# Eighteen scan slots over four head pairs: six in each of the first three, none in the last

## The chip, the cores and the metric

The kernel runs on one core of one Trainium2 chip. The metric is device time in microseconds (us) of one execution. TensorE (PE in the profile) does the matrix products, VectorE (DVE) and ScalarE (ACT) move and transform data, GpSimd (POOL) does element-wise work between SBUF tiles, and SyncE (SP) issues the DMAs.

## The reference, cut to what matters

One layer of a streaming encoder is computed for a prompt of 1024 tokens and a sample of 64 tokens with 2048 cached keys. The two head groups in the middle are what this case is about: latent attention with 8 heads, and an RWKV-7 scan with 8 heads. Both read one input projection; their outputs meet again in one output projection.

```python
# attention, per block of queries: softmax over latent and rotary scores
s = (einsum('bqhc,bkc->bhqk', q_lat, ckv) + einsum('bqhr,bkr->bhqk', q_rope, krope)) * SM_SCALE
p = softmax(where(mask, s, -inf));  o = einsum('bhqk,bkc->bqhc', p, ckv)
# scan, one token after another
sa = einsum('bhvk,bhk->bhv', S, -kk_t)
S  = S * w_t + sa * (kk_t * a_t) + v_t * k_t
y  = einsum('bhvk,bhk->bhv', S, r_t)
```

A token of the prompt attends to all tokens up to the end of its own chunk of 64; the sample attends to the cache and to itself. The scan starts from zero for the prompt and from a given state for the sample.

## The kernel before, in words

The two head groups are computed in one stage, interleaved by hand, in which TensorE takes one instruction stream in a fixed order. Ahead of it lie the input projection and the norms, behind it the output norm of the scan, the output projection and the feed-forward part.

**Attention.** The heads go in four pairs (`PAIRS`, index `hp`). A pair is a list of units made by `pair_units`: keys (7 units; the first pair makes its own, and every pair but the last makes those of the next pair at its end), queries (6), values of the keys (7, called value), and then the softmax part over 17 jobs. A job is a chunk of 64 queries for both heads; the prompt's jobs go from the longest (job 15, 1024 keys) to the shortest (job 0, 64 keys), and the sample is job 16, put in the middle with its scores in 4 parts. Per job the units are scores (TensorE, line 1884), a row maximum (VectorE, 1447 or 1440), exp (ScalarE, 1063), norm, which is a reciprocal and a scaling (VectorE, 1465 and 1466), one or more turns (transposes of the probabilities, TensorE, 1896, copied out of PSUM by ScalarE, 1075), values (TensorE, 1911), and per block of jobs an out (VectorE, 1472). Two PSUM halves hold scores and one bank holds the transposes, so scores x waits for exp x-2, and a turn waits for the copy of the turn in front of it.

**Scan.** The scan goes in 18 slots (`SLOTS`), one for each of the 17 chunks (16 of the prompt, one of the sample) and a short last one. A slot s prepares the triangular system of chunk s and inverts it by levels, and finishes chunk s-1 with the state (right side, solve, state and y). On TensorE it has 13 steps (`SLOT_UNITS`), in `slot_tensor`: products (1766), turns (1773, 1775), then level_x (1788) and level_t (1796, 1799) in turn, with right_side (1808, 1810), solve (1819) and state_and_y (1827 to 1833) in between. Between the steps lie a masking by VectorE (1370), copies by ScalarE (958, 992 to 995), additions by VectorE (1388) and level products by GpSimd (749). The last slot has 4 steps.

**Order.** `interleave` puts the steps of a pair's slots evenly between the pair's units, by their counts and not by their durations; VectorE, ScalarE and TensorE each run it with the same lists, so all three queues have the same order. The counts of units that are spread over are 107 in the first pair, 100 in the middle ones, 93 in the last. The slots of the pairs are 0 to 4, 5 to 8, 9 to 12 and 13 to 17. The two middle pairs are one loop body, run twice with the pair index in a register. GpSimd runs all slots in a loop of its own that knows nothing of the pairs.

**SyncE.** For each slot `slot_moves` waits until the inputs of the next chunk were used, loads the chunk after that (line 603), and stores the y of the chunk before (624). Once a pair, in its second slot, it waits for the pair's last value unit and loads the projection weights `aw` of the next pair (629). After the last slot it stores the states (644, 647), waits for the last out and for the last stores, and loads all of y back (653), for which TensorE waits with the first product of the output norm (1995).

Of the kernel before, what the change touches and what calls it, by code (L numbers as in the profile page):

```python
# [30 lines left out]
PAIRS = HEADS // 2  # L31
# [36 lines left out]
PROMPT_JOBS = list(reversed(range(TP // C)))  # L68
# [30 lines left out]
def pair_units(first, last):  # L99

    units = [("keys", l, 0) for l in range(len(K_CHUNKS)) if first]
    units += [("query", l, 0) for l in range(2 * len(CH))] + [("value", g, 0) for g in range(len(V_GROUPS))]
    next_keys = [("keys", l, 1) for l in range(len(K_CHUNKS)) if not last]
    scored, out, before = 0, None, None
    blocks = OUT_BLOCKS

    def scores(count):
        nonlocal scored
        new = range(scored, min(scored + count, N_SCORES))
        scored += len(new)  # L110
        units.extend(("scores", x, 0) for x in new)
        if not new and next_keys:
            units.append(next_keys.pop(0))
        return [("exp", x, 0) for x in new]

    units += scores(2) + [("norm", JOB_ORDER[0], 0)]
    for i, job in enumerate(JOB_ORDER):
        groups = [x for x, turn in enumerate(TURNS) if turn[0] == job]
        for x in groups:
            units.append(("turn", x, 0))  # L120
            if out is not None:
                units.append(("out", out, 0))
                out = None
            if x == groups[0]:
                if i + 1 < JOBS:
                    units.append(("norm", JOB_ORDER[i + 1], 0))
                exps = [] if job == SAMPLE_JOB else scores(2 if i < SAMPLE_PARTS else 1)
            if x == groups[-1]:
                units += exps
            if before is not None:  # L130
                units.append(("values", before, 0))
                if TURNS[before][0] != job and any(TURNS[before][0] == x[-1] for x in blocks):
                    out = TURNS[before][0]
            before = x
    return units + [("values", before, 0), ("out", JOB_ORDER[-1], 0)] + next_keys


FIRST_UNITS, MID_UNITS, LAST_UNITS = pair_units(True, False), pair_units(False, False), pair_units(False, True)


def unit_counts(units):

    return [int(kind not in ("exp", "norm", "out")) for kind, _, _ in units]


SLOTS = TP // C + 2
# [35 lines left out]
def build(nc, d):  # L182
    with ExitStack() as ctx:
        def sem(name):
            return ctx.enter_context(nc.semaphore(name))
# [138 lines left out]
        state_in, state_ready = sem("state_in"), sem("state_ready")  # L324
# [171 lines left out]
        def slots(emit, numbers, first=0):  # L496

            return (unit for x in numbers for unit in emit(first + x, x % 2))

        def slot_units(numbers):  # L500
            return sum(SLOT_UNITS if x < SLOTS - 1 else LAST_SLOT_UNITS for x in numbers)
# [5 lines left out]
        def interleave(one, costs, other, steps_other):  # L507


            done, work = 0, 0  # L510
            for cost in costs:
                next(one)
                work += cost
                while done * sum(costs) < work * steps_other:
                    next(other)
                    done += 1
            assert next(one, None) is None and next(other, None) is None

        FIRST_SLOTS, MID_SLOTS, LAST_SLOTS = range(0, 5), range(1, 5), range(SLOTS - 5, SLOTS)

        block = ctx.enter_context(nc.Block())

# [2 lines left out]
        def _(sp):  # L525
# [100 lines left out]
            def slot_moves(s, x, hp, aw_at):  # L626
                if x == aw_at:
                    sp.wait_ge(vp_mm, 7 * hp + 7)
                    sp.dma_start(aw[:, :], d["att_w"][hp + 1, :, :]).then_inc(aw_in, 16)
                if not isinstance(s, int) or s + 3 <= CHUNKS:  # L630
                    next_load(s + 1, (x + 1) % 2)
                if not isinstance(s, int) or s >= 1:
                    store_y(s - 1, (x - 1) % 2)

            next_load(0, 0)
            for x in FIRST_SLOTS:
                slot_moves(x, x, 0, 1)
            with sp.Fori(1, PAIRS - 1) as hp:
                for x in MID_SLOTS:
                    slot_moves(4 * hp + x, x, hp, 2)  # L640
            for x in LAST_SLOTS[:-1]:
                slot_moves(x, x, PAIRS - 1, None)
            sp.wait_ge(c_sev, CHUNKS + 1)
            sp.dma_start(d["wkv"][0, :, :], state[0][:, :, :].rearrange("p a b -> p (a b)")).then_inc(state_out, 16)
            store_y(CHUNKS, 0)
# [128 lines left out]
        def _(act):  # L774
            step = Steps(act, s_step)
# [244 lines left out]
            def attend_scalar(hp, units):  # L1020
                for kind, x, ahead in units:
                    if kind == "keys":
                        put_keys(x, hp + ahead)
                    elif kind == "query":
                        put_query(x, hp)
                    elif kind == "value":
                        put_value(x, hp)
                    elif kind == "exp":
                        exponentials(x, hp)
                    elif kind == "turn":  # L1030
                        put_probs(x, hp)
                    yield
# [42 lines left out]
                nc.scalar.copy(pt[:, x % RING, 0:P * (t1 - t0)], ps[:, 4, 0:P * (t1 - t0)]).then_inc(t_ev, 1)  # L1075

            prepare_scalar(0, 0)
            interleave(attend_scalar(0, FIRST_UNITS), unit_counts(FIRST_UNITS), slots(slot_scalar, FIRST_SLOTS), slot_units(FIRST_SLOTS))
            with step.loop(range(1, PAIRS - 1), 4 * 3) as hp:
                interleave(attend_scalar(hp, MID_UNITS), unit_counts(MID_UNITS), slots(slot_scalar, MID_SLOTS, 4 * hp), slot_units(MID_SLOTS))  # L1080
            interleave(attend_scalar(PAIRS - 1, LAST_UNITS), unit_counts(LAST_UNITS), slots(slot_scalar, LAST_SLOTS), slot_units(LAST_SLOTS))


            def y_squares(j):
# [112 lines left out]
        def _(dve):  # L1197
            step = Steps(dve, v_step)
# [290 lines left out]
            def attend_vector(hp, units):  # L1489
                for kind, x, ahead in units:  # L1490
                    if kind == "keys":
                        put_keys(x, hp + ahead)
                    elif kind == "query":
                        put_query(x, hp)
                    elif kind == "scores":
                        job_max(x, hp)
                    elif kind == "norm":
                        job_norm(x, hp)
                    elif kind == "out":
                        put_out(x, hp)  # L1500
                    yield
# [1 line left out]
            dve.wait_ge(state_ready, 4)  # L1503
            prepare_sums(0, 0)
            prepare_rows(0, 0)
            interleave(attend_vector(0, FIRST_UNITS), unit_counts(FIRST_UNITS), slots(slot_vector, FIRST_SLOTS), slot_units(FIRST_SLOTS))
            with step.loop(range(1, PAIRS - 1), 12 + len(PROMPT_JOBS) + 4 + 4 * 8) as hp:
                interleave(attend_vector(hp, MID_UNITS), unit_counts(MID_UNITS), slots(slot_vector, MID_SLOTS, 4 * hp), slot_units(MID_SLOTS))
            dve.wait_ge(state_in, 16)
            interleave(attend_vector(PAIRS - 1, LAST_UNITS), unit_counts(LAST_UNITS), slots(slot_vector, LAST_SLOTS), slot_units(LAST_SLOTS))  # L1510


            dve.wait_ge(y_back, 16 * KR)
# [146 lines left out]
        def _(pe):  # L1660
# [303 lines left out]
            def attend_tensor(hp, units):  # L1964
                for kind, x, ahead in units:
                    if kind == "keys":
                        keys(x, hp + ahead)
                    elif kind == "query":
                        query(x, hp)
                    elif kind == "value":  # L1970
                        value(x, hp)
                    elif kind == "scores":
                        scores(x, hp)
                    elif kind == "turn":
                        turn(x, hp)
                    elif kind == "values":
                        values(x, hp)
                    yield

            pe.wait_ge(state_ready, 4)  # L1980
            interleave(attend_tensor(0, FIRST_UNITS), unit_counts(FIRST_UNITS), slots(slot_tensor, FIRST_SLOTS), slot_units(FIRST_SLOTS))
            with pe.Fori(1, PAIRS - 1) as hp:
                interleave(attend_tensor(hp, MID_UNITS), unit_counts(MID_UNITS), slots(slot_tensor, MID_SLOTS, 4 * hp), slot_units(MID_SLOTS))
            pe.wait_ge(state_in, 16)
            interleave(attend_tensor(PAIRS - 1, LAST_UNITS), unit_counts(LAST_UNITS), slots(slot_tensor, LAST_SLOTS), slot_units(LAST_SLOTS))


            pe.wait_ge(y_back, 16 * KR)
# [189 lines left out]
```

## Time and profile before

| what | value |
|---|---|
| median of 3 runs | 2198.28 us (2195.06 to 2204.36) |
| the profiled execution, its own time | 2200.16 us |
| its span, first to last instruction | 2198.4 us |
| mean granted TensorE clock | 0.943 |
| TensorE busy | 1894.6 us (86%) |
| VectorE, ScalarE, GpSimd busy | 46%, 29%, 9% |
| the interleaved stage, by the first keys and the last values unit | 461.3 to 1105.6 us |

The span counts from the first to the last instruction of the core, and 1.76 us of the execution's own time lie around it. Times in rows are counted from the start of the span. In the rows of a timeline a row with xN merges N neighbouring instructions, and square brackets give the idle time of that engine ahead of it with what ended it; "issue" means that the profile names nothing. A float32 matmul shows as two records.

### The profile page before, as it was taken

To read this page: it belongs to the slowest core of one execution; us is meant where nothing else is said; L and a number is where in the kernel's file an instruction comes from. 1 tells how busy PE (TensorE), PEld (TensorE's weight loads), DVE (VectorE), ACT (ScalarE), POOL (GpSimd) and SP (SyncE) were. 2 spreads that over 40 slices of the span, in tenths; PEclk is the share of its full clock that TensorE was granted. 3 is DMA by queue.
4 is the path that set the end of the run, shared out by engine and by line. 5 is a ranking of instruction groups with operands and counts; after the bars stand their busy time and mean duration, and the time that the engine had idled before them with its cause. 6 is when DMAs were issued, how large, how long until landed. Compare 5 with 4: busy or idle time off the path is not lost. (4 is left out here: it accounts for less than half of the span.)

```text
span 2198.4 us, 41294 instructions
## 1 busy us (share of the span) xinstructions
PE 1894.6 (86%) x17130; PEld 1654.5 (75%) x17130; DVE 1003.5 (46%) x1523; ACT 628.0 (29%) x1209; POOL 206.9 (9%) x285
## 2 busy tenths in 40 slices
PE   5999975259999999998942985999999999999996
PEld 3999953127766766766722974999999999999995
DVE  3675453734454554445546138243334233423347
ACT  4423243023434434434422225212111211121114
POOL 0000000022332232422400000000000000000000
PEclk8999997679999999999975998999999999999998
DMA  8344107530110100100042102111101101110122
GB/s 303 124 155 133 57 10 190 144 119 28 36 35 31 36 20 31 36 19 21 10 146 93 56 32 88 39 58 49 46 23 58 48 22 47 58 49 22 47 111 82
DMA packets 108760, 148.94 MB, mean 68 GB/s; under 512 B 66385, under 2 KB 81361, under 8 KB 108145
## 3 DMA queue, kind: packets, MB, share of 16 engines
q1 hardware_dynamic: 108592, 146.46, 20.7%
q8 instruction: 135, 2.21, 0.4%
q14 instruction: 33, 0.26, 0.0%
HBM read 115.95 MB, written 30.50 MB: 67 GB/s over the span
## 5 line engine op out<-in xcount | busy, mean ns | idle before, releaser
L403 PE MATMUL ps<-hhi,whi 128*128 128x364 f32 (+1 forms) x1728 | 571.4, 331 | 82.4 <-DVE wlo L396 48.0
L403 PE MATMUL ps<-hlo,whi 128*128 128x364 f32 (+1 forms) x1728 | 571.0, 330 | 0.0
L403 PE MATMUL ps<-hhi,wlo 128*128 128x364 f32 (+1 forms) x1728 | 570.7, 330 | 0.0
L403 PEld LDWEIGHTS ps<-hhi,whi 128*128 128x128 f32 x1728 | 327.5, 190 | 84.5 <-issue 68.8
L403 PEld LDWEIGHTS ps<-hhi,wlo 128*128 128x128 f32 x1728 | 327.4, 189 | 0.0
L403 PEld LDWEIGHTS ps<-hlo,whi 128*128 128x128 f32 x1728 | 327.3, 189 | 0.0
L396 DVE TENSOR_TENSOR wlo<-wraw,whi 128x1024 fp32r<-128x1024 f32 x74 | 90.5, 1224 | 407.6 <-ACT whi L392 405.6
L749 POOL TENSOR_TENSOR nlev<-gm,con 64x256 f32<-64x256 f32 x204 | 156.5, 767 | 230.7 <-DVE gm L1370 216.7
L1608 DVE TENSOR_TENSOR acc<-acc,ps 128x364 f32<-128x364 f32 (+1 forms) x240 | 126.7, 532 | 101.7 <-PE ps L2024 101.7
L2024 PE MATMUL ps<-ahi,dhi 128*128 128x364 f32 (+1 forms) x480 | 158.5, 330 | 2.4 <-DVE acc L1608 2.4
L2024 PE MATMUL ps<-alo,dhi 128*128 128x364 f32 (+1 forms) x480 | 157.5, 328 | 0.0
L2024 PE MATMUL ps<-ahi,dlo 128*128 128x364 f32 (+1 forms) x480 | 157.3, 328 | 0.0
L1149 ACT ACTIVATE sil<-ps 128x364 f32<-128x364 f32 (+1 forms) x66 | 30.1, 471 | 359.9 <-PE ps L403 359.9
L1388 DVE TENSOR_TENSOR tt<-tt,ps 128x512 f32<-128x512 f32 (+1 forms) x85 | 53.9, 634 | 147.9 <-PE ps L1799 121.8
L445 PE MATMUL ps<-sq,con 128*128 128x364 f32 (+1 forms) x192 | 71.2, 531 | 31.1 <-ACT sq L432 30.9
L1884 PE MATMUL ps<-kt,qt 96*64 96x512 f32 (+8 forms) x512 | 92.8, 481 | 2.9 <-ACT vt L1048 2.9
L2024 PEld LDWEIGHTS ps<-ahi,dhi 128*128 128x128 f32 x480 | 90.1, 188 | 5.8 <-DVE acc L1608 5.6
L2024 PEld LDWEIGHTS ps<-alo,dhi 128*128 128x128 f32 x480 | 90.3, 188 | 0.0
L2024 PEld LDWEIGHTS ps<-ahi,dlo 128*128 128x128 f32 x480 | 90.1, 188 | 0.0
L392 ACT CAST whi<-wraw 128x1024 fp32r<-128x1024 f32 x74 | 77.0, 1044 | 44.2 <-DMA wraw<-in_w_tiles 44.2
L1075 ACT COPY pt<-ps 128x384 f32<-128x384 f32 (+3 forms) x120 | 57.2, 477 | 104.0 <-PE ps L1896 102.5
L445 PEld LDWEIGHTS ps<-sq,con 128*128 128x128 f32 x192 | 40.9, 218 | 58.8 <-issue 42.6
(216 smaller groups left out, 2559.7 us busy)
## 6 DMA issues: line engine op xcount, KB each, us to landing
wraw<-in_w_tiles SPq DMA_DIRECT2D x72, 512.0 KB, 3.6
late<-in_ada_t SPq DMA_DIRECT2D x32, 512.0 KB, 3.5
ci<-scan SPq DMA_DIRECT2D x17, 768.0 KB, 4.5
draw<-in_w_down SPq DMA_DIRECT2D x20, 512.0 KB, 3.5
slab<-in_ada_w SPq DMA_DIRECT2D x4, 2048.0 KB, 19.2
scan<-mix SPq DMA_DIRECT2D x12, 512.0 KB, 4.3
x<-in_x_t SPq DMA_DIRECT2D x4, 1456.0 KB, 10.6
x<-x_mid SPq DMA_DIRECT2D x1, 4352.0 KB, 13.2
```

Source lines behind the costliest of these rows:

```text
L392: nc.scalar.copy(whi[u][:, :, :], wraw[u][:, :, :]).then_inc(w_hi, 1)
L396: nc.vector.tensor_tensor(wlo[u][:, :, :], wraw[u][:, :, :], whi[u][:, :, :].bitcast(F32), ALU.subtract).then_inc(w_lo, 1)
L403: mm = nc.tensor.matmul(ps[:, 3 * u + c, 0:n], w[u][:, k, :], x[:, k, a:a + n], start=(k == 0 and w is whi and x is hhi), stop=(k == KD - ...
L445: mm = nc.tensor.matmul(ps[:, 6 + q % 2, 0:n], ones, sqbuf[piece % 2][:, i - 4 * j, 0:n], start=(i == 0), stop=(i == k - 1))
L749: nc.gpsimd.tensor_tensor(nlev[r, l, :, :], gm[u][r, e, :, 0:C], lv, ALU.mult).then_inc(c_lev, 1)
L1075: nc.scalar.copy(pt[:, x % RING, 0:P * (t1 - t0)], ps[:, 4, 0:P * (t1 - t0)]).then_inc(t_ev, 1)
L1149: nc.scalar.activation(sil[c][:, 0:n], ps[:, c, 0:n], ACT.Silu).then_inc(sil_ready, 1)
L1388: nc.vector.tensor_tensor(t2, t2, ps[:, WB, 0:n * PAIRS * C], ALU.add).then_inc(c_tev, 1)
L1608: nc.vector.tensor_tensor(acc[:, k, a:a + n], acc[:, k, a:a + n], ps[:, 6 + x % 2, 0:n], ALU.add).then_inc(d_added, 1)
L1884: mm = nc.tensor.matmul(ps[64 * e:64 * e + 64, 2 * (x % 2) + b, 0:n], qt[e][0:96, q0:q0 + C], kt[e][0:96, k0:k0 + n], start=True, stop=True)
L2024: mm = nc.tensor.matmul(ps[:, 6 + x % 2, 0:n], w[u][:, P * k:P * k + P], y[:, slot + u, a:a + n], start=(u == 0 and w is dhi and y is ahi) ...
```

## The change

The slots of the four pairs become 0 to 5, 6 to 11, 12 to 17 and none. All four pairs are written out for VectorE, ScalarE, TensorE and SyncE, so the loop over the two middle pairs, and its register arithmetic in waits and addresses, is gone on these engines. The wait for the sample's starting state moves from the fourth pair to the third. SyncE loads `aw` in the third slot of each of the first three pairs. GpSimd's program stays as it is.

```diff
-        FIRST_SLOTS, MID_SLOTS, LAST_SLOTS = range(0, 5), range(1, 5), range(SLOTS - 5, SLOTS)
+        PAIR_SLOTS = [range(0, 6), range(6, 12), range(12, SLOTS), range(0)]
+        PAIR_UNITS = [FIRST_UNITS, MID_UNITS, MID_UNITS, LAST_UNITS]
...
             next_load(0, 0)
-            for x in FIRST_SLOTS:
-                slot_moves(x, x, 0, 1)
-            with sp.Fori(1, PAIRS - 1) as hp:
-                for x in MID_SLOTS:
-                    slot_moves(4 * hp + x, x, hp, 2)
-            for x in LAST_SLOTS[:-1]:
-                slot_moves(x, x, PAIRS - 1, None)
+            for hp in range(PAIRS - 1):
+                for i, x in enumerate(PAIR_SLOTS[hp]):
+                    if x == SLOTS - 1:
+                        break
+                    slot_moves(x, x, hp, x if i == 2 else None)
...
-            interleave(attend_vector(0, FIRST_UNITS), unit_counts(FIRST_UNITS), slots(slot_vector, FIRST_SLOTS), slot_units(FIRST_SLOTS))
-            with step.loop(range(1, PAIRS - 1), 12 + len(PROMPT_JOBS) + 4 + 4 * 8) as hp:
-                interleave(attend_vector(hp, MID_UNITS), unit_counts(MID_UNITS), slots(slot_vector, MID_SLOTS, 4 * hp), slot_units(MID_SLOTS))
-            dve.wait_ge(state_in, 16)
-            interleave(attend_vector(PAIRS - 1, LAST_UNITS), unit_counts(LAST_UNITS), slots(slot_vector, LAST_SLOTS), slot_units(LAST_SLOTS))
+            for hp in range(PAIRS):
+                if hp == 2:
+                    dve.wait_ge(state_in, 16)
+                interleave(attend_vector(hp, PAIR_UNITS[hp]), unit_counts(PAIR_UNITS[hp]), slots(slot_vector, PAIR_SLOTS[hp]), slot_units(PAIR_SLOTS[hp]))
...
             pe.wait_ge(state_ready, 4)
-            interleave(attend_tensor(0, FIRST_UNITS), unit_counts(FIRST_UNITS), slots(slot_tensor, FIRST_SLOTS), slot_units(FIRST_SLOTS))
-            with pe.Fori(1, PAIRS - 1) as hp:
-                interleave(attend_tensor(hp, MID_UNITS), unit_counts(MID_UNITS), slots(slot_tensor, MID_SLOTS, 4 * hp), slot_units(MID_SLOTS))
-            pe.wait_ge(state_in, 16)
-            interleave(attend_tensor(PAIRS - 1, LAST_UNITS), unit_counts(LAST_UNITS), slots(slot_tensor, LAST_SLOTS), slot_units(LAST_SLOTS))
+            for hp in range(PAIRS):
+                if hp == 2:
+                    pe.wait_ge(state_in, 16)
+                interleave(attend_tensor(hp, PAIR_UNITS[hp]), unit_counts(PAIR_UNITS[hp]), slots(slot_tensor, PAIR_SLOTS[hp]), slot_units(PAIR_SLOTS[hp]))
```

ScalarE has the same three interleave calls, without the wait for the state, and gets the same loop written out.

## Rows read from the trace of the kernel before

**Rows 1.** The page: the chain that ended last, shares of the span by engine.
```profile
PE 36%; DVE 3%; issue 1%; DVEq 0%
```

**Rows 2.** Windows: bounds, length; PE, PEld, DVE, ACT, POOL busy (instructions); clock, DMA.
```profile
483.60:646.95 163.35, 152.11 (x2517) 110.66 (x2515) 82.18 (x180) 62.48 (x157) 47.50 (x66) 0.98 0.11 34
646.95:801.60 154.65, 143.75 (x2339) 103.86 (x2336) 76.98 (x169) 61.76 (x152) 46.42 (x64) 0.99 0.10 31
801.60:954.53 152.93, 143.90 (x2337) 104.64 (x2339) 74.97 (x167) 60.61 (x150) 46.92 (x64) 0.99 0.10 31
954.53:1105.60 151.07, 139.28 (x2379) 103.84 (x2375) 74.79 (x155) 57.98 (x146) 46.03 (x64) 0.98 0.04 12
```

**Rows 3.** Waits of PE in the stage: waited-for engine, us in total, times, longest.
```profile
PE ps L1911 <- issue: 12.9, 13, 2.0
PE ps L1896 <- DVE pr L1466: 9.5, 4, 3.2
PE ps L1788 <- ACT vz L995: 4.0, 6, 1.0
PE ps L1884 <- ACT vt L1048: 2.9, 4, 1.0
PE ps L1796 <- ACT xt L958: 2.8, 5, 0.9
...
PE ps L1944 <- issue: 1.6, 1, 1.6
```

**Rows 4.** Timeline of PE late in the first pair: start, us, instructions.
```profile
611.00 0.68 PE L1788 MATMUL ps<-tt,nlev 64*64 64x64 f32 x16
611.62 0.55 PE L1896 MATMUL ps<-con,pr 128*128 128x128 f32 x3
...
614.50 1.71 PE L1766 MATMUL ps<-ar,bk 64*128 64x128 f32 x16
```

**Rows 5.** Timeline of DVE and ACT at the softmax start of the second pair.
```profile
682.77 1.23 DVE L1447 TENSOR_REDUCE sm<-ps 128x1 f32<-128x1024 f32 x1 [3.72 <-PE ps L1884]
...
683.47 0.37 ACT L958 COPY xt<-ps 128x256 f32<-128x256 f32 x1 [3.03 <-PE ps L1788]
...
684.11 1.11 ACT L1063 ACTIVATE pr<-ps,sm 128x1024 f32<-128x1024 f32 x1
685.13 0.19 ACT L1063 ACTIVATION_READ_ACCUMULATOR pr<-ps,sm 128x1 f32 x1
685.15 1.16 DVE L1447 TENSOR_REDUCE sm<-ps 128x1 f32<-128x960 f32 x1 [0.41 <-PE ps L1884]
...
686.42 0.75 DVE L1466 TENSOR_SCALAR pr<-pr,sm 128x1024 f32<-128x1024 f32 x1
...
688.30 0.59 ACT L1075 COPY pt<-ps 128x512 f32<-128x512 f32 x1 [0.80 <-PE ps L1896]
...
690.21 0.69 DVE L1388 TENSOR_TENSOR tt<-tt,ps 128x512 f32<-128x512 f32 x1 [3.04 <-PE ps L1799]
```

**Rows 6.** Timeline of DVE and ACT, the same operations for a short job.
```profile
1089.19 0.42 DVE L1447 TENSOR_REDUCE sm<-ps 128x1 f32<-128x256 f32 x1 [0.69 <-PE ps L1884]
...
1089.65 0.47 ACT L1063 ACTIVATE pr<-ps,sm 128x256 f32<-128x256 f32 x1 [0.40 <-DVE sm L1447]
...
1091.93 0.35 DVE L1466 TENSOR_SCALAR pr<-pr,sm 128x256 f32<-128x256 f32 x1
```

**Rows 7.** Timeline at the end of the stage: last store, last out, first reload.
```profile
1105.05 0.33 SPq L624 DMA_DIRECT2D y_chunks<-yb  x1
...
1105.65 0.29 DVE L1472 COPY oatt<-ps 128x128 f32<-128x128 f32 x1 [0.75 <-PE ps L1911]
1106.80 6.96 SPq L653 DMA_DIRECT2D yt<-y_chunks  x4
```

**Rows 8.** Windows, columns as in Rows 2: two stretches with many idle gaps.
```profile
989.00:1009.00 20.00, 16.83 (x177) 9.12 (x178) 9.80 (x17) 7.16 (x16) 1.45 (x2) 0.83 0.14 47
1128.00:1147.00 19.00, 12.49 (x36) 6.34 (x36) 12.95 (x10) 8.83 (x14) 0.00 (x0) 1.00 0.17 71
```

More of the change, by code:

```diff
@@ L1077, in _ @@
             prepare_scalar(0, 0)
[L1078 to L1081, printed above, removed]
+            for hp in range(PAIRS):
+                interleave(attend_scalar(hp, PAIR_UNITS[hp]), unit_counts(PAIR_UNITS[hp]), slots(slot_scalar, PAIR_SLOTS[hp]), slot_units(PAIR_SLOTS[hp]))
             def y_squares(j):
@@ L1980, in _ @@
             pe.wait_ge(state_ready, 4)
-            interleave(attend_tensor(0, FIRST_UNITS), unit_counts(FIRST_UNITS), slots(slot_tensor, FIRST_SLOTS), slot_units(FIRST_SLOTS))
-            with pe.Fori(1, PAIRS - 1) as hp:
-                interleave(attend_tensor(hp, MID_UNITS), unit_counts(MID_UNITS), slots(slot_tensor, MID_SLOTS, 4 * hp), slot_units(MID_SLOTS))
-            pe.wait_ge(state_in, 16)
-            interleave(attend_tensor(PAIRS - 1, LAST_UNITS), unit_counts(LAST_UNITS), slots(slot_tensor, LAST_SLOTS), slot_units(LAST_SLOTS))
+            for hp in range(PAIRS):
+                if hp == 2:
+                    pe.wait_ge(state_in, 16)
+                interleave(attend_tensor(hp, PAIR_UNITS[hp]), unit_counts(PAIR_UNITS[hp]), slots(slot_tensor, PAIR_SLOTS[hp]), slot_units(PAIR_SLOTS[hp]))
             pe.wait_ge(y_back, 16 * KR)
```

## The prediction

> **What bounds the kernel now.** The chain that ended last is read first, and it stops short of the place of the change: its shares add up to two fifths of the span [rows 1], so it reaches back to about 1320 us, behind the end of the interleaved stage at 1105.6. So the stage is read by windows, one for each pair, cut at the first query of each. TensorE is busy 152.11 of 163.35 us, 143.75 of 154.65, 143.90 of 152.93 and 139.28 of 151.07 us, at a granted clock of 0.98 or 0.99; the next one, VectorE, for about half of each [rows 2]. So TensorE's order is the bound, and its products are the same before and after. What can change is its idle time: 11.24 + 10.90 + 9.03 + 11.79 = 43.0 us over the four pairs.
>
> The waits of TensorE say who makes it [rows 3]. Attention makes 26.9 us: 12.9 ahead of values (line 1911), 9.5 ahead of the first turn of each pair, 2.9 ahead of the first scores and 1.6 ahead of one query. The other 16.1 us stand ahead of scan steps, such as 4.0 us for the copies of v and 2.8 us for those of the level products. By the code's order the softmax parts of the four pairs held about 13.5 slots' worth of steps; the rest lay beside keys, queries and value units, whose long products cover the scan's waits. So a slot in a softmax part costs 16.1 / 13.5 = 1.2 us of idle time.
>
> **The change part by part.**
>
> *The price of a slot, for the lengths of the pairs.* A group of 16 small products takes 0.62 us from start to start, and the products step 1.71 us [rows 4]. A slot has 21 such groups and two of turns; some overlap the next, so I take 0.58 us for one: 23 x 0.58 + 1.7 = 15.0 us. That work only moves. The first pair gets one slot more, the second two more, the third 18 us more (slot 17 has only three and a half us), and the fourth loses four slots and the short one, 63 us.
>
> *The fourth pair without scan.* Its work on TensorE is 139.28 - 63 = 76 us. Its idle time must be walked through, since no row shows attention alone.
> First turn: maximum 1.23, exp 1.11 + 0.19, the second maximum 1.16 ahead of the scaling on VectorE's queue, then reciprocal and scaling 0.9 [rows 5]. From the end of the first scores that is 1.23 + 0.5 (until the second scores are done) + 1.16 + 0.9 and hops of 0.05 to 0.1 us: the turn comes 2.35 us after the second scores. The four pairs waited 2.4 us each on average [rows 3], so this wait neither needs nor loses the scan's cover.
> Long jobs: scores may not start before ScalarE has copied the last turn (0.59) and done an exp (1.0 + 0.19) [rows 5], 2.0 us with hops; a values and a turn unit of some 0.6 us each (0.55 for three transposes [rows 4]) lie in front. 0.75 us a job, four jobs: 3.0.
> Sample: six turns, each behind the copy of the one before, 0.15 us each, and 0.5 at its entry: 1.4.
> Short jobs: maximum 0.42, exp 0.47 + 0.19, reciprocal 0.15, scaling 0.35 [rows 6] and hops, 2.0 us, against 1.7 us of other units: 0.3 for each of eight jobs, 2.4.
> With 0.8 for the rest the pair idles 10 us, against 11.79 now; by these sums it lasts 76 + 10 = 86 us. Bounds: 8 (no gap at long jobs beyond half of this) and 14 (hops twice as long).
>
> *The first three pairs with denser scan.* About 13.7 slots fall into softmax parts, hardly more than before, but two gaps out of three between scan steps now hold one attention unit of about 0.5 us, where the middle pairs had two. A level product needs ScalarE's copy (0.37 us, 0.5 with hops) and the next one VectorE's addition (0.69, 0.9 with hops) [rows 5]: a single unit covers the first and leaves up to 0.4 us of the second, and ahead of the first level half a us of the copies of v stays bare, as it does now (4.0 us in 6 waits [rows 3]). Walking the slot with the most single units I find 1.9 us; a slot like those of now costs 1.2. I take 1.5, as the other slots have longer units between: 13.7 x 1.5 = 20.6 us. Bounds: 0.85 (the two middle pairs alone) and 2.5 (each gap bare, and queues on VectorE, whose share rises as its work is denser too).
> Attention's waits in these pairs: (26.9 - 1.6) / 4 = 6.3 a pair; about 1.1 goes, since the out copy no longer queues behind the scan's state update on VectorE: 5.2 x 3 = 15.6. Bounds 4 and 6.3 a pair.
>
> *The loop written out.* The one jump back on TensorE shows as 1.6 us of idle time ahead of a query [rows 3], and it goes; it is not in the 15.6. Nothing is priced for longer code: the first and the fourth pair are written out now and idle no more than the middle ones [rows 2]. The Trainium skill, Advanced Engine Details and Errata, Control Flow Timing, gives about 0.1 us for a compare and branch. The row has 1.6 us, so more than the branch is in it; by the page the forecast would be 1.5 us later, an estimate from its figure.
>
> *Moved queues.* SyncE's y stores and both states leave some 80 us earlier, its queue is free after that, and a pure fourth pair asks it for nothing. Its wait for the value units ahead of `aw` now comes in the third slot of six, when they are long done, so the chunk load and the y store queued behind it lose nothing; the loads stay two slots, over 40 us, ahead of their use. If that cover went, a chunk load would cost its few us once a pair. GpSimd's order is untouched. The wait for the sample's state is for a load issued before the stage.
>
> *The end of the stage.* The reload of y starts at 1106.80, 0.86 us after the last out copy ends (1105.65 + 0.29), because the last y store left at 1105.05 [rows 7]. After the change only the copy is waited for: 0.7 us gained; the 13 us of reload behind it stay.
>
> **The sum.** After: 20.6 + 15.6 + 10 = 46.2 us of idle time, against 43.0: +3.2; less 0.7 at the end: +2.5. The profiled execution took 2200.16 us itself, so 2202.7; the median of the runs shown lies 1.9 us lower, which makes 2201.
>
> **The rivals.**
> *Scan-bound pairs* (slower). The scan's own chain sets the pace in the dense pairs, 2.5 us a slot: 34 + 15.6 + 10 = 60, +17, less 0.7: 2214 on the median's scale. For it: the first pair, with five slots, idles more than the third with four [rows 2]. Against: the engines behind that chain are half idle.
> *Better filled* (the other side: faster). More scan steps lie between attention units, and the dense pairs pay 0.85 a slot as the middle pairs do now, 4 us for attention, and the fourth pair 8: 11.6 + 12 + 8 = 32, -11, less 0.7: 2186. It decides below 32 us of idle time. For it: of the middle pairs' idle time most is attention's. Against: the first turn's 2.4 us stay in every pair.
> *A slower clock in the fourth pair*. Its 60 us of softmax have 10 us of gaps. One 20 us stretch with gaps runs at 0.83 now, but a stretch with 6.5 us of gaps in 19 ran at 1.00 [rows 8], so gaps alone do not decide. At 0.83 the 50 us of products take 10 us more: 2211. The Trainium skill, TensorE: Matmul & The Clock Gate, section A second HAM failure mode: psum-queue depth-cycling, says that frequent short idles between groups make the clock swing between its two levels, which would bring about this rival; the trace agrees in one of the two stretches only.
>
> **How the numbers follow.** Forecast 0.50, scan-bound 0.18, better filled 0.19, clock 0.13. The forecast's own range is 2193 to 2210, by the bounds of the slot price that lie nearest and of the fourth pair. With both signs outside, the range reaches from 2187 to 2216. 0.5%, 11 us, is about what a measurement of this kernel can tell from no change: below 2187 lie 0.12 of better filled and 0.03 of the forecast's low edge, above 2209 lie 0.15 of scan-bound, 0.07 of the clock case and 0.06 of the forecast's upper edge. Faster 0.15, same 0.57, slower 0.28.
>
> **What would show it.** First query to next first query should be near 179, 185 and 174 us, and the fourth pair 86 us; idle time on TensorE near 12 us in each of the first three and 10 in the fourth. Gaps ahead of line 1788 and 1796 should grow, that ahead of the query of the third pair should be gone, and the reload should follow the last out by 0.2 us. The prediction is wrong if the fourth pair takes over 95 us, if gaps ahead of scan steps exceed 30 us, or if the stages outside change.

## The result and the profile after

The changed kernel takes 2223.01 us (median of three, 2218.18 to 2228.45) against 2198.28. The ratio is 1.0105, 95% interval 1.0064 to 1.0146: about 1% slower, 24.7 us by the medians, outside the predicted range of 2187 to 2216. The profiled execution is the longest of the three: 2228.45 us, span 2226.7, mean granted clock 0.933, against 2198.4 and 0.943. So its stages must explain 28.3 us.

Windows of the changed kernel, cut at the first query of each pair, columns as in [rows 2]:

```profile
487.44:669.12 181.68, 167.82 (x2861) 123.28 (x2859) 90.09 (x199) 69.08 (x173) 58.74 (x82) 0.98 0.11 36
669.12:870.14 201.02, 184.74 (x3059) 138.18 (x3057) 95.73 (x206) 71.70 (x181) 69.07 (x96) 0.93 0.10 33
870.14:1045.59 175.45, 163.23 (x2796) 121.22 (x2794) 86.23 (x181) 67.10 (x167) 57.66 (x80) 0.99 0.06 20
1045.59:1128.70 83.11, 75.55 (x843) 49.64 (x839) 38.63 (x85) 35.13 (x85) 0.00 (x0) 0.96 0.02 5
```

Three pairs lie within 3 us of the forecast 179, 174 and 86. The second was to take 185 and takes 201, and its clock is 0.93. All four last 641.3 us, 19.3 more than in [rows 2].

The waits of TensorE in the four pairs (what was waited for: us in total, times, longest) show where the idle time now stands. The line numbers of one statement differ by a few from kernel to kernel: 1784 here is 1788 before.

```profile
PE ps L1892 <- DVE pr L1463: 10.9, 8, 2.7
PE ps L1784 <- issue: 9.7, 17, 2.0
PE ps L1907 <- issue: 7.0, 8, 1.6
PE ps L1784 <- ACT vz L994: 6.5, 10, 1.2
PE ps L1769 <- DVE gm L1367: 3.8, 7, 0.6
PE ps L1792 <- ACT xt L957: 2.9, 9, 0.7
```

Against [rows 3], waits ahead of values fell from 12.9 to 7.0 us and the query's 1.6 us are gone; those ahead of scan steps grew, most of all at the level products (line 1784). Added up from TensorE's timeline, the gaps of the four pairs are 48.1 us against 42.0 (the windows, which also count gaps under 0.15 us, say 49.9 against 43.0): 25.3 against 15.2 at scan steps, 22.8 against 26.9 at attention steps.

Idle time is a third of the 19.3 us. For the clock, each window of 4 us in the pairs is multiplied by one minus its granted clock: 22.2 us are lost in this way after, 10.2 before. Length less gaps less this loss is 571.0 us after and 569.8 before: the same work. So the pairs' 19.2 us (by the timeline) are **6.0 of idle time, 12.0 of clock** and 1.2 of rest, before rounding.

Outside the pairs: the first query starts 3.8 us later (487.44 against 483.60), from the last values to the first feed-forward product 249.7 us pass instead of 252.6, and the feed-forward part up to its last product takes 830.6 instead of 822.5. 19.2 + 3.8 - 2.9 + 8.1 = 28.2. Of the 3.8 us, 2.6 are there at the first keys already (463.95 against 461.31) and are not counted to the change: the first keys started anywhere from 459.2 to 464.9 us in the twelve profiles of the table below. The other 1.2 us belong to it: with six slots one more level product, 16 instructions, stands ahead of the first query, and from the first keys to the first query all kernels with six slots take 23.2 to 23.6 us, the others 22.3 to 22.6. The 8.1 us was in no part of the prediction; by the clock, 11.1 us are lost in that part after and 4.3 before.

Where the largest new wait comes from, in the timeline of TensorE and VectorE in the second pair (start, us, instructions, idle before):

```profile
773.48 0.57 PE L1907 MATMUL ps<-pt,vt 128*64 128x64 f32 x12
776.07 1.12 PE L1784 MATMUL ps<-tt,nlev 64*64 64x64 f32 x16 [2.02 <-issue]
...
771.42 1.71 DVE L1458 TENSOR_SCALAR spr<-spr,sm 128x528 f32<-128x528 f32 x4
773.05 0.75 DVE L1444 TENSOR_REDUCE sm<-ps 128x1 f32<-128x576 f32 x1
773.72 0.41 DVE L1356 TENSOR_TENSOR ar<-ci,pinc 128x256 f32<-128x256 f32 x1
774.05 0.42 DVE L1357 TENSOR_TENSOR ar<-ci,pinc 128x256 f32<-128x256 f32 x1
774.38 0.41 DVE L1358 TENSOR_TENSOR bk<-ci,pneg 64x256 f32<-64x256 f32 x1
774.82 0.42 DVE L1359 TENSOR_TENSOR bk<-ci,pneg 64x256 f32<-64x256 f32 x1
775.28 0.69 DVE L1385 TENSOR_TENSOR tt<-tt,ps 128x512 f32<-128x512 f32 x1
```

The view writes "issue" at 776.07, but the level product waits for the addition of line 1385, which ends at 775.97. That addition stands on VectorE's queue behind the sample job's normalisation (1458), a maximum, and the four products that prepare the next slot (`prepare_rows`, 1356 to 1359). In the same timeline sixteen small products take 1.12 us from here on and not 0.68. Windows of the same pair say the same:

```profile
711.00:722.00 11.00, 9.33 (x55) 5.69 (x56) 5.07 (x9) 2.17 (x5) 1.45 (x2) 0.66 0.01 1
776.00:794.00 18.00, 16.06 (x167) 13.59 (x169) 3.54 (x8) 3.67 (x9) 8.53 (x12) 0.53 0.16 52
```

The first stretch lies at the 2.66 us wait of the pair's first turn, the second behind the 2.02 us wait. 0.53 is nearly all of it at 1.2 GHz.

The end of the stage, from the timeline after (TensorE, VectorE, SyncE):

```profile
1127.92 0.76 PE L1907 MATMUL ps<-pt,vt 128*64 128x64 f32 x8
1128.72 0.29 DVE L1469 COPY oatt<-ps 128x128 f32<-128x128 f32 x1 [0.90 <-PE ps L1907]
1129.04 7.05 SPq L652 DMA_DIRECT2D yt<-y_chunks  x4
1141.33 3.68 PE L1990 MATMUL ps<-yt,con 128*128 128x364 f32 x6 [12.65 <-DMA yt<-y_chunks]
```

The reload now starts right behind the last out copy (1128.72 + 0.29), not 0.86 us behind it as in [rows 7].

### The profile page after: what moved, and what is told of

Same layout as the page of the kernel before. It is cut to its first block and busy times, and to the rows that moved or that the text cites. A ratio compares the mean times of both kernels' runs of the same rounds, so it can differ in the third digit from the quotient of the medians.

```text
span 2226.7 us, 40546 instructions
## 1 busy us (share of the span) xinstructions
PE 1916.1 (86%) x17130; PEld 1670.5 (75%) x17130; DVE 1006.1 (45%) x1523; ACT 627.6 (28%) x1209; POOL 205.4 (9%) x285
## 6 DMA issues: line engine op xcount, KB each, us to landing
x<-x_mid SPq DMA_DIRECT2D x1, 4352.0 KB, 13.6
```

## The experiments

Ten runs followed, one of them (e1) without an edit. "Gaps" and "lost" are the idle time and the clock loss of the four pairs as defined above, "feed-forward" runs from its first product to TensorE's last; these columns are from one profiled execution each, in us. Ratios are to the kernel before as it was timed beside each run. One profile is one draw: e6, whose edit lies behind the pairs, has pairs 2.9 us shorter than before, with 3.4 us less lost to the clock.

| kernel | median us | ratio, 95% interval | pairs | gaps | lost | feed-forward |
|---|---|---|---|---|---|---|
| before | 2198.28 | 1 | 622.0 | 42.0 | 10.2 | 822.5 |
| changed | 2223.01 | 1.0105 (1.0064 to 1.0146) | 641.2 | 48.1 | 22.2 | 830.6 |
| e1 changed again | 2225.32 | 1.0105 (1.0083 to 1.0128) | 637.5 | 48.8 | 17.0 | 831.4 |
| e2 written out, old slots | 2205.29 | 1.0023 (1.0010 to 1.0035) | 622.1 | 40.2 | 13.6 | 830.3 |
| e3 rows later | 2219.28 | 1.0085 (1.0065 to 1.0104) | 631.6 | 48.2 | 10.2 | 830.4 |
| e4 filled | 2208.81 | 1.0040 (1.0023 to 1.0057) | 630.7 | 46.0 | 6.8 | 821.0 |
| e5 shifted | 2217.80 | 1.0087 (1.0065 to 1.0109) | 642.6 | 49.1 | 22.2 | 823.6 |
| e6 before, shifted | 2200.00 | 1.0010 (0.9995 to 1.0024) | 619.1 | 42.8 | 6.8 | 824.2 |
| e7 before, filled | 2194.92 | 0.9984 (0.9970 to 0.9997) | 618.9 | 37.8 | 6.8 | 824.0 |
| e8 slots 5, 5, 5, 3 | 2205.36 | 1.0022 (1.0006 to 1.0039) | 617.3 | 39.1 | 10.3 | 830.7 |
| e9 5, 5, 5, 3 filled | 2187.99 | 0.9949 (0.9935 to 0.9962) | 608.2 | 33.9 | 0.0 | 826.6 |
| e10 changed, both mends | 2206.77 | 1.0041 (1.0027 to 1.0054) | 627.4 | 43.5 | 5.1 | 822.3 |

**e1, the changed kernel once more** (no edit).

> The changed kernel once more. Three theories of its 24.7 us. Order theory: steps of the six-slot second pair fall on the same stretch of VectorE as the short job's normalisation, TensorE stands still for 2.0 us at 776.07, and behind this and the 2.66 us wait of the first turn the granted clock is 0.5 to 0.7 for a while; it is in the written order, so it comes back in every execution: 2215 to 2228 us, the second pair again 198 to 203 us long, with a stretch at clock 0.5 behind the same stall. Chance theory (which stretches lose their clock differs from run to run): the stall comes back, the half clock behind it need not, second pair 187 to 203 us, time 2205 to 2228. Density theory (six slots in a pair leave no room, every slot waits 1.9 us instead of 1.2): 2215 to 2228, and the idle time is spread evenly over slots 6 to 11.

The 2.0 us wait came back, at 771.84, and the second pair lasted 196.9 us, just under the order theory's band and inside the chance theory's. The gaps are not spread evenly, as they would be by the density theory: at scan steps slots 6 to 11 have 0.0, 1.0, 4.0, 1.0, 2.3 and 3.4 us. Windows of e1: the pair, the first turn, the level product:

```profile
669.20:866.10 196.90, 180.06 (x3059) 135.20 (x3057) 95.75 (x206) 71.62 (x181) 69.18 (x96) 0.96 0.11 34
713.00:724.00 11.00, 10.63 (x150) 7.78 (x150) 6.54 (x11) 5.09 (x12) 5.21 (x7) 1.00 0.01 1
772.00:790.00 18.00, 15.91 (x167) 13.40 (x165) 3.54 (x8) 3.67 (x9) 9.14 (x13) 0.53 0.18 52
```

The same 2.66 us wait ahead of the first turn cost no clock here (1.00 behind it, 0.66 in the other profile), while behind the 2.0 us wait the clock fell again. So the waits belong to the order, and the fall of the clock behind the first turn is partly chance. Behind the 2.0 us wait it fell in all four profiles that have this wait (changed, e1, e4, e5), for 8.5, 8.5, 5.1 and 8.5 us.

**e2, the pairs written out, the slots as before.**

```
-        PAIR_SLOTS = [range(0, 6), range(6, 12), range(12, SLOTS), range(0)]
+        PAIR_SLOTS = [range(0, 5), range(5, 9), range(9, 13), range(13, SLOTS)]
```

The `aw` load goes back to a pair's second slot, the wait for the sample's state to the fourth pair.

> Pairs written out as in the changed kernel, but the slots as before (5, 4, 4, 5). Order theory and density theory: as before less the 1.58 us gap ahead of the third pair's query: 2194 to 2202 us, pairs of 163, 155, 151 and 151 us. Code theory (the middle pairs as straight code make every engine fetch more and issue later): 2208 to 2223, with more gaps that the waits put down to issue, in the two middle pairs above all.

The pairs are as long as before (622.1 us; the query's gap is gone, and 3.4 us more are lost to the clock), and yet the kernel is 0.23% slower. It lies in the feed-forward part: 830.3 us instead of 822.5, in code that no edit touches. None of the theories had that: 2205.29 us lies between their bands, and the code theory, which expected longer code to cost time, looked for it in the pairs.

**e3, one VectorE step later in slot 8.**

```
-                if more:
+                if more and s != 8:
                     prepare_rows(s + 1, 1 - u)
...
                     invert_level(s, u, l)
+                    if s == 8 and l == 4:
+                        prepare_rows(s + 1, 1 - u)
                     yield
```

> The changed kernel with one VectorE step moved: in slot 8 the four products that prepare the next slot (1.66 us) stand behind the addition of inversion level 4 and no longer ahead of it. Order theory: the 2.02 us stall at 776.07 shrinks below 0.7 us, the stretch at half clock behind it (776 to 793, some 8 us lost) goes, second pair 191 to 195 us, time 6 to 10 us under the changed kernel: 2211 to 2217. Density theory: the wait is passed on to the next scan step, second pair 199 to 202, time 2220 to 2224. Chance theory: the stall goes, and the clock is lost elsewhere: between the two.

Timeline of e3 at the same place, VectorE, then TensorE:

```profile
766.46 1.71 DVE L1460 TENSOR_SCALAR spr<-spr,sm 128x528 f32<-128x528 f32 x4
768.08 0.75 DVE L1446 TENSOR_REDUCE sm<-ps 128x1 f32<-128x576 f32 x1
768.75 0.68 DVE L1385 TENSOR_TENSOR tt<-tt,ps 128x512 f32<-128x512 f32 x1
769.34 0.42 DVE L1356 TENSOR_TENSOR ar<-ci,pinc 128x256 f32<-128x256 f32 x1
...
769.53 0.68 PE L1786 MATMUL ps<-tt,nlev 64*64 64x64 f32 x16 [0.43 <-issue]
```

The wait is 0.43 us, the groups behind it take 0.68 us, and the granted clock of the 18 us around it is 1.00. The second pair lasts 194.2 us, inside the order theory's band, with gaps of 48.2 us in the four pairs as before the edit and 5.1 us lost in this pair instead of 8.5 to 15.4: the time saved is clock, not idle time, since what was taken from this wait came back at others (24.1 us at scan steps and 24.1 at attention steps, for 25.3 and 22.8). By the medians the gain is 3.7 us against the first run of the changed kernel and 6.0 against e1, of an expected 6 to 10. The median of 2219.28 lies 2.3 us above the order theory's band, where the chance theory put it; all five executions (2216.35 to 2222.11) lie under all four of e1 (2222.55 to 2226.20), and the profiled one is the fastest of the five.

**e4, the first turn's wait filled.** In `turn`, ahead of the wait:

```
+                if x == 0:
+                    for _ in range(10):
+                        nc.tensor.transpose(ps[:, 4, 0:P], ident, ident)
                 pe.wait_ge(p_norm, N_NORMS * hp + P_END[job])
```

> The changed kernel with ten 128x128 transposes of the identity, results unused, ahead of the wait of each pair's first turn, so that TensorE is not idle for the whole of the 2.66, 2.66, 2.18 and 2.32 us there (ten are 1.6 us at full clock by the rows of the turns, 2.8 us at half). Order theory with the clock as the price: the half-clock stretches behind the first turns (527, 712, 1074; some 12 us lost in all) shrink, the stall at 776 stays: 2211 to 2218 us. Density theory: the work fills idle time only, 2222 to 2226. If the half clock comes from something other than the stall: 2222 to 2226 as well, with the clock behind the first turns as low as before.

Timeline of e4 at the first turn of the second pair:

```profile
704.84 1.31 PE L1889 MATMUL ps<-con 128*128 128x128 f32 x10
707.57 0.63 PE L1895 MATMUL ps<-con,pr 128*128 128x128 f32 x4 [1.42 <-DVE pr L1463]
```

TensorE is busy for 1.31 of the 2.7 us, and the clock behind all four first turns stays at 1.00. The stall of 2.02 us at the level product is still there, with 5.1 us lost behind it. The kernel is faster than the changed one by 14 us, more than expected: in the profile the pairs are 10.5 us shorter, and the feed-forward part, 821.0 us, 9.6 us.

**e5 and e6, the code behind the pairs moved.** The same edit in the changed kernel and in the kernel before, where TensorE waits for the reloaded y:

```
+            for _ in range(80):
+                pe.sem_inc(waited, 1)
             pe.wait_ge(y_back, 16 * KR)
```

> The changed kernel with 80 semaphore increments added on TensorE's queue behind the last pair, where it waits for the reloaded y, so that the code of the feed-forward loop lies elsewhere. Placement theory (the feed-forward part is 831 us instead of 822 because behind its loop's jumps a second gap of 0.8 to 1.4 us appears and the clock falls, and this hangs on where the code lies): the part is 821 to 824 us, the second gaps go, time 2212 to 2219; or it stays at 831 if this shift meets the same layout. Rival (the longer part has to do with what the pairs leave behind, or is chance): 830 to 832, time 2220 to 2228. Pairs in both: 637 to 642 us.

> The kernel before with the same 80 semaphore increments at the same place. Placement theory: its feed-forward part can lose its good place: 822 to 831 us, time 2198 to 2208. Rival: 822 us, time 2196 to 2201. The pairs stay at 622 us in both.

Windows of the feed-forward part, of the kernel before, the changed one and e5:

```profile
1358.20:2180.66 822.46, 811.62 (x4799) 801.78 (x4800) 303.15 (x477) 155.05 (x242) 7.38 (x1) 0.99 0.14 47
```

```profile
1378.36:2208.95 830.59, 817.49 (x4799) 806.23 (x4800) 303.36 (x477) 155.05 (x242) 7.38 (x1) 0.99 0.14 47
```

```profile
1378.27:2201.82 823.55, 812.47 (x4799) 802.63 (x4800) 303.44 (x477) 155.03 (x242) 7.39 (x1) 0.99 0.14 47
```

The same instructions take 8.1 us more, and 80 increments ahead of them take 7.0 us back. That is as the placement theory says; the pairs of e5, 642.6 us, are 0.6 us over what was expected. The place is the loop over groups. TensorE's timeline where its body first starts, in the same three kernels:

```profile
1628.32 0.43 PE L403 MATMUL ps<-hhi,whi 128*128 128x364 f32 x1 [2.86 <-issue]
```

```profile
1648.59 0.43 PE L403 MATMUL ps<-hhi,whi 128*128 128x364 f32 x1 [3.00 <-issue]
...
1651.37 0.67 PE L403 MATMUL ps<-hhi,wlo 128*128 128x364 f32 x1 [0.92 <-issue]
1651.84 0.50 PE L403 MATMUL ps<-hhi,whi 128*128 128x364 f32 x1
```

```profile
1647.43 0.43 PE L403 MATMUL ps<-hhi,whi 128*128 128x364 f32 x1 [2.61 <-issue]
```

A start of the body leaves a gap of 2.4 to 3.1 us in all profiles, but for the second of the three starts of e4, which has none. In the changed kernel, and in e1, e2, e3 and e8, a second gap of 0.6 to 1.4 us ends some 3 us behind two of the three starts (none over 0.4 us in the seven other profiles), and the part loses 11 to 13 us at the lower clock instead of the 4 to 9 of the others. In the DMA view of 9 us around this start the queue of instructions moved, in the changed kernel and in e5 (packets, MB, share):

```profile
q8 instruction: 3, 0.05, 2.2%
```

```profile
q8 instruction: 2, 0.03, 1.7%
```

So the longer part goes with the place of the code. The five profiles with it are those of pairs written out and nothing added to TensorE's queue; e5 differs from the changed kernel in the increments alone. It was the new length of the written-out pairs that moved the loop, as e2 shows with the slots as before. The Trainium skill, Runtime: NRT & Kernel Launch, section Instruction fetch mechanics, says that instructions are streamed in blocks and that a taken branch to code outside the current blocks has to wait for a fetch. The gap at a start agrees with that: in the changed kernel the first lasts from 1645.59 to 1648.59 us, and a packet of this queue starts at 1645.79. The second gap does not show it: it lasts from 1650.45 to 1651.37 us, and in that time no packet moves; the second is over at 1649.91 and the third starts at 1652.59. A third packet comes as early (4.0 us) behind the start at 1799.81, which has no second gap. In e5 it comes 14.8 us behind the start. In e4 no packet moves from 1757.7 to 1924.4 us, and the start without a gap lies in this stretch, at 1785.05. So the packets show that the loop lies elsewhere, and what makes the second gap is not shown; each part is from one profile. By time e5's gain is less sure than by the profile: 2217.80 against 2223.01 and 2225.32, with intervals of the ratio that overlap. e6 tells nothing more: its part is 1.7 us longer, and its time is that of the kernel before within its interval; its pairs took 619.1 us and not the 622 that were expected.

**e7, the kernel before with the filled wait** (the edit of e4).

> The kernel before with ten transposes of the identity ahead of each pair's first turn, as in the changed kernel with filled waits. Clock theory: of the 10.2 us that its four pairs lose at the lower clock all but 0 to 4 come back, pairs of together 612 to 617 us, time 2187 to 2194 if the feed-forward part stays at 822 us, 2196 to 2203 if the added code moves it to 831. Rival (the clock falls anyway, and the transposes only fill idle time): pairs 621 to 624 us, time 2197 to 2207.

Pairs of 618.9 us and 2194.92 us: between the two cases. The loss fell only to 6.8 us: 3.4 in the third pair (1.7 behind waits of 1.43 and 1.53 us at its start, behind the loop's jump, and 1.7 behind one of 1.14 us ahead of values), 1.7 in the second, and 1.7 behind the filled first turn of the fourth, which still waited 1.93 us. The pairs are no shorter than those of e6, which have no filling (619.1 us, 6.8 lost), so the 0.16% by time can't be put down to the filling.

**e8 and e9, slots 5, 5, 5, 3, then with the filled wait.**

```
+        PAIR_SLOTS = [range(0, 5), range(5, 10), range(10, 15), range(15, SLOTS)]
```

> Slots 5, 5, 5, 3, pairs written out. Density theory (idle at scan steps grows with the slots in a pair, 15.1 us in all at 5, 4, 4, 5 and 25.3 at 6, 6, 6, 0): 17 to 21 us, evenly spread, pairs of together 625 to 631. Order theory (what counts is which steps of VectorE meet): one or two waits of 2 us or more hold the difference, with half clock behind them, if the short job's normalisation meets a slot's preparation; else 15 to 17 us and pairs of 620 to 625. Time: pairs as said, feed-forward 822 or 831, 2200 to 2214.

> Slots 5, 5, 5, 3 written out, with the ten transposes ahead of each pair's first turn. Together the theories of the clock and of the code's place say: the stalls of 1.9 to 2.7 us at the first turns are filled, of the 10.3 us that the pairs lost at the lower clock 0 to 4 are left, pairs of together 608 to 613 us; the added transposes put the feed-forward loop where it lay in the changed kernel with filled waits, 821 to 825 us instead of 831. Time 2184 to 2193, under both kernels. If one of the two does not carry over: 2194 to 2200.

Windows of e9:

```profile
487.60:648.00 160.40, 150.10 (x2525) 110.21 (x2525) 82.23 (x180) 62.40 (x157) 47.51 (x66) 1.00 0.11 34
648.00:816.50 168.50, 158.34 (x2709) 116.81 (x2707) 90.55 (x187) 66.32 (x166) 58.95 (x80) 1.00 0.10 33
816.50:985.70 169.20, 158.85 (x2709) 117.14 (x2707) 90.61 (x187) 66.32 (x166) 58.92 (x80) 1.00 0.09 29
985.70:1095.80 110.10, 106.31 (x1669) 76.88 (x1665) 56.42 (x117) 46.77 (x116) 22.97 (x32) 1.00 0.02 7
```

In e8 the gaps at scan steps are 21.2 us, between the 15.2 of the old slots and the 25.3 of the new, and just over the 17 to 21 that the density theory expected: density raises them, as this theory says, and no wait of the order theory's kind stands out. But attention's gaps fall further, the pairs are 4.7 us shorter than before, under the bands of both theories, and the feed-forward part takes it back. In e9 the clock is 1.00 in all four pairs and the pairs are 13.8 us shorter than before. e9 beats both kernels, by 0.5% and 1.6%. Its feed-forward part is 826.6 us, 1.6 us outside what was expected: the place found in e4 did not carry over fully. No second gap appears, but all three starts have their gap, where e4's second has none, and 8.8 us are lost to the clock, 6.0 in e4.

**e10, the changed kernel with the edits of e3 and e4.**

> The changed kernel with both mends: the four products behind inversion level 4 in slot 8, and the ten transposes ahead of each first turn. If the 24.7 us are idle time (6), lower clock in the pairs (7 to 12) and the place of the feed-forward loop (9), only the idle time and the transposes' own time should be left: pairs of together 622 to 627 us with under 5 us lost at the lower clock, feed-forward 821 to 825, time 2197 to 2205. If something else holds part of it: 2208 or more, as with the filled waits alone.

Pairs 627.4 us, 5.1 us lost, feed-forward 822.3: the profile is nearly as expected (627.4 for at most 627, 5.1 for under 5), and the time of 2206.77 us lies 1.8 us above its band, under the 2208 of the rival. The profiled execution was the lowest of the six (2203.47), which is inside. With both mends 0.41% remains of 1.05%. The gaps are 1.5 us above those of before, the loss 5.1 us below, and the 40 transposes take about 5 us themselves (1.31 for ten in e4's row).

## Why the prediction was wrong

**Where it failed: the clock.** The sum had no term for it, though the pairs of before already lost 10.2 us in this way. The rival "a slower clock in the fourth pair" had the mechanism, but put it into the pair with the most gaps, and there it cost 3.4 us. It cost 8.5 to 15.4 us in the second pair, behind single waits of 2.0 and 2.66 us (three profiles of this order). "Gaps alone do not decide" was right; what to look for was one long wait: the stretch of [rows 8] at 0.83 holds the longest wait of the stage, 3.17 us ahead of the fourth pair's first turn at 997.53, and the clock fell at 998.09. In the eight profiles without filling, the 32 first turns waited 1.87 to 3.17 us, and behind 24 of them 1.7 to 6.8 us were lost within 20 us. In the four profiles with filling this was so behind one of 16. Over all twelve profiles the clock fell 44 times in the pairs, each time during a wait of TensorE of over 1 us or within 4 us behind it: at 38 of the 52 waits of 1.5 us and more, at 6 of the 60 between 1.0 and 1.5, at none of the 181 between 0.6 and 1.0 (waits in a stretch already at 1.2 GHz left out). It is not a rule for every place: in the second stretch of [rows 8], behind the pairs, three waits of 1.65 us brought no fall. The rule that the prediction cites there (the Trainium skill, TensorE: Matmul & The Clock Gate, section A second HAM failure mode: psum-queue depth-cycling: frequent short idles swing the clock) is not borne out here: the fourth pair, with its many short gaps, lost 1.7 to 3.4 us in the three profiles of this order, all of it behind its one first turn.

**Where it failed: "nothing is priced for longer code".** Its reason was misread: the first and fourth pair, with 11.24 and 11.79 us, do idle more than the middle ones, with 10.90 and 9.03 [rows 2]. The argument looked at the pairs alone, and there longer code cost nothing that shows (e2: 622.1 us). The price came 500 us later, 8.1 us in the feed-forward loop. "If the stages outside change" was the sign named for a wrong prediction, and it is the one that came.

**A size that was off: idle time.** The sum was +3.2, measured +6.0 (6.9 by the windows, which the sum went by). The slot price was walked at 1.9 us and then set to 1.5, a middle towards the slots of before; 25.3 / 13.7 is 1.85, so the walk was right, for the average: the slots of the second pair range from 0.0 to 3.8 us (4.0 in e1). The largest is slot 8, which has the 2.0 us wait in it, a meeting on VectorE's queue that the walk by single slots could not see. Attention's term was too high: 25.6 us forecast, 22.8 measured, all of it in the fourth pair, 6.9 and not 10. There the first turn waited 2.32 us, for a walk of 2.35; the jobs behind the sample were priced at 2.4 us and idled 0.8. The bound named for a wrong forecast, 30 us at scan steps, was not passed, and the scan-bound rival (2.5 us a slot) did not come.

**What held.** The slot price of 15 us: by length less idle time less clock loss (windows) the four pairs changed by +15.7, +29.0, +19.3 and -63.7 us, for +15, +30, +18 and -63, and so the lengths of the first, third and fourth pair. The gap ahead of the query went. The reload followed the last out at once, and from the last values to the first mean product 12.65 us pass instead of 13.39; whether that 0.7 is the change's is not shown, since the five further profiles with the same order of moves (e1, e3, e4, e5, e10) took 12.6 to 13.7. Most of the other 2.2 us up to the feed-forward part fits the clock: in the 9 us behind the first mean product it was 0.82, and 0.51 before.

**What stays open.** Why the clock falls behind some waits of 2 to 3 us and not behind others of the same order and length, which alone moved the loss of one order of instructions between 17.0 and 22.2 us; and what exactly the second gap in the feed-forward loop waits for.

## What to carry to other kernels

Moving work between stages changes which instructions meet on the engines beside the bound one: walk each queue through the densest stretch, not only one average slot, and look for single waits of TensorE, here of 1.5 us and more, because the clock behind them can cost several times the wait. Filling such a wait with work whose result nobody reads shortened the pairs in three of the four kernels where it was tried (e4 by 10.5 us against the changed kernel and 6.8 against e1, e9 by 9.1 against e8, e10 by 4.2 against e3); in e7 no gain is shown. The added instructions also moved the code behind, so the gain by time is not the filling's alone. Writing loops out moves all the code behind them; time a kernel with the same order of work and only the new code length before the rest is put down to the order.

## What was unexpected of the hardware

Eighty semaphore increments on TensorE's queue, in a place where it waits anyway, shortened by 7.0 us, in one profile each, a part of 830.6 us that starts 250 us later. And the same wait of 2.66 us in the same order was followed by 5.1, 0 and 6.8 us of lost clock in three profiles.
